# Last two expert pairs added by one-hot matmuls, row fetch and projection of p moved into the expert loop

**Trace summary.** One profiled execution on the slowest core, in us unless ns is written; L12 is line 12 of the kernel. 1 busy time (PEld: TensorE's weight loads), 2 busy tenths in 40 slices (PEclk: granted clock), 3 DMA queues, 4 the chain that ended last, 5 costly groups with the idle time before them and its releaser, 6 DMA issues.

```text
span 1190.0 us, 14406 instructions
## 1 busy us (share of the span) xinstructions
PE 1093.3 (92%) x5734; PEld 588.0 (49%) x5734; DVE 357.9 (30%) x730; ACT 234.2 (20%) x546; POOL 116.4 (10%) x147
## 2 busy tenths in 40 slices
PE   7999999999899787789999989999999988778898
PEld 5434445547555444444444644344764555444443
DVE  1124125534631111112531314332463211111251
ACT  3231223222100000003442122332210000000330
POOL 9100120000211111101000000100011111110000
PEclk9999999999999999899999999999999998999999
DMA  9911101015999999996721231500689999999711
GB/s 294 327 72 71 71 1 72 1 53 213 368 418 420 421 421 420 419 383 249 283 90 70 87 117 44 167 1 18 218 324 389 418 421 421 421 420 418 286 62 44
DMA packets 66361, 280.02 MB, mean 235 GB/s; under 512 B 11083, under 2 KB 14395, under 8 KB 40712
## 3 DMA queue, kind: packets, MB, share of 16 engines
q1 hardware_dynamic: 52472, 252.00, 54.4%
q0 software_dynamic: 10016, 17.39, 4.1%
q10 hardware_dynamic: 3824, 9.96, 2.2%
HBM read 271.33 MB, written 24.18 MB: 248 GB/s over the span
## 4 chain that ended last, share of the span: by engine, by line
PE 68%; DMA 26%; DVE 3%; ACT 1%; SPq 1%; issue 1%; POOLq 0%; ACTq 0%
DMA ring<-in_moe_w_up_dram 23%; PE psum_banks L1598 11%; PE psum_banks L527 10%; PE psum_banks L1912 9%; PE psum_banks L457 8%; PE psum_banks L933 5%; PE psum_banks L1624 4%; PE psum_banks L925 4%; PE psum_banks L944 2%; PE psum_banks L537 2%; DMA ring<-in_ple_w_gate_dram 2%; PE psum_banks L637 2%; PE psum_banks L442 1%; PE psum_banks L1334 1%; PE psum_banks L1367 1%; PE psum_banks L583 1%
## 5 line engine op out<-in xcount | busy, mean ns | idle before, releaser
L1598 PE MATMUL psum_banks<-ring,work 128*64 128x256 f32 x1952 | 237.6, 397 | 47.9 <-DMA ring<-in_moe_w_up_dram 36.1
L1598 PEld LDWEIGHTS psum_banks<-ring,work 128*64 128x64 f32 x1952 | 159.2, 143 | 132.1 <-issue 70.9
L1624 PE MATMUL psum_banks<-ring,work 128*64 128x512 f32 x512 | 118.6, 605 | 5.3 <-DMA ring<-in_moe_w_down_dram 2.1
L527 PE MATMUL psum_banks<-ring,aT 128*128 128x512 f32 x256 | 115.2, 607 | 3.4 <-DMA ring<-in_even_w_in_dram 3.4
L1912 PE MATMUL psum_banks<-ring,aT 128*128 128x512 f32 x256 | 111.3, 593 | 3.9 <-DMA ring<-in_ple_w_gate_dram 3.9
L457 PE MATMUL psum_banks<-ring,work 128*128 128x512 f32 x208 | 92.5, 603 | 0.8 <-ACT work L1135 0.8
L1641 DVE TENSOR_TENSOR work<-work,psum_banks 128x256 f32<-128x256 f32 x32 | 13.5, 421 | 243.6 <-ACT work L1660 243.5
L527 PEld LDWEIGHTS psum_banks<-ring,aT 128*128 128x128 f32 x256 | 49.0, 195 | 62.5 <-issue 62.5
L1560 POOL DMA_INDIRECT aT<-x_rows,x_row x30 | 30.6, 1020 | 490.3 <-DVE y_row L1535 270.5
L1912 PEld LDWEIGHTS psum_banks<-ring,aT 128*128 128x128 f32 x256 | 48.0, 190 | 61.7 <-issue 61.7
L1660 ACT ACTIVATE work<-psum_banks 128x256 f32<-128x256 f32 x32 | 12.3, 383 | 312.5 <-PE psum_banks L1598 312.5
(11 more groups left out here) (295 smaller groups left out, 1114.3 us busy)
## 6 DMA issues: line engine op xcount, KB each, us to landing
ring<-in_moe_w_down_dram SPq DMA_DIRECT2D x64, 1024.0 KB, 24.0
ring<-in_moe_w_up_dram SPq DMA_DIRECT2D x62, 1024.0 KB, 24.2
ring<-in_moe_w_gate_dram SPq DMA_DIRECT2D x60, 1024.0 KB, 25.5
ring<-in_even_w_in_dram SPq DMA_DIRECT2D x10, 1024.0 KB, 18.9
ring<-in_ple_w_gate_dram SPq DMA_DIRECT2D x8, 1024.0 KB, 18.0
ring<-in_odd_w_in_dram SPq DMA_DIRECT2D x7, 1024.0 KB, 11.8
ring<-in_even_w_out_dram SPq DMA_DIRECT2D x4, 1024.0 KB, 12.3
x_rows<-work ACTq DMA_DIRECT2D x8, 512.0 KB, 5.1
```

The costliest lines, as they stand in the source:

```text
L527: last = pe.matmul(PS[:, bank, :], aT[:, c, P * t:P * (t + 1)], slot(n0 + c // 4, 4)[:, c % 4, :], start=(c == 0), stop=(c == KC - 1))
L1598: last = pe.matmul(PS[CAP * e:CAP * (e + 1), 4, FE * part:FE * (part + 1)], xT[:, q, c, CAP * e:CAP * (e + 1)], weights(l, it, q, 2 * part ...
L1624: last = pe.matmul(PS[CAP * e:CAP * (e + 1), 6 + n, :], hidT[:, q, f, CAP * e:CAP * (e + 1)], weights(l, it, q, 4 + e)[:, f, HALF * n:HALF ...
```

**Timings so far.**

- median of 3 runs: 1191.19 us (1189.3 to 1193.14)
- profiled execution: 1191.75 us, span 1190.0 us
- TensorE (PE) matmul busy: 1093.3 us, 92%
- VectorE (DVE) / ScalarE (ACT) / GpSimd (POOL) busy: 357.9 / 234.2 / 116.4 us
- DMA moved: 280.02 MB, mean 235 GB/s
- mean granted TensorE clock: 0.981
- L1598 gate and up, PE: 237.6 us busy, 47.9 us idle before
- L1890 projection of p, PE, in the first layer: 14.00 us busy
- L1912 gate of the embedding, PE: 111.3 us busy, 3.9 us idle before

**Computes.**

```python
def hierarchical_moe(x, w_coarse, b_coarse, w_fine, b_fine, w_gate, w_up, w_down):
    ...
    top_v, top_i = lax.top_k(fine, TOP_K)
    p_e = jax.nn.softmax(top_v, axis=-1) * p_g
    expert_id = g_idx[:, None] * EXPERTS_PER_GROUP + top_i
    combine = jnp.einsum('tk,tke->te', p_e, jax.nn.one_hot(expert_id, N_EXPERTS, dtype=jnp.float32))
    h = jax.nn.silu(jnp.einsum('td,edf->tef', x, w_gate)) * jnp.einsum('td,edf->tef', x, w_up)
    h = h * combine.astype(h.dtype)[..., None]
    return jnp.einsum('tef,efd->td', h, w_down)

for i in range(DEPTH):                       # DEPTH = 2
    ...                                      # mixer, h = h + mix
    m = rmsnorm(h, norm_ffn[i]).reshape(B * S, D)
    h = h + hierarchical_moe(m, ...).reshape(B, S, D)
    gate = jax.nn.sigmoid(rmsnorm(h, ple_norm[i]) @ ple_w_gate[i])
    h = h + gate * (p[i] @ ple_w_proj[i])    # p[i] is 512 x 256
```

**Patch.**

- The rows of the last four experts (pairs 14 and 15) are no longer scattered to `y_rows`. A one-hot matrix with the routing weights (`wpairT`) multiplies their result in SBUF, into PSUM, and VectorE adds that to `h`. `y_rows` is zeroed once at the start, and rows of those experts get weight zero when the rest is added.
- The rows of tile 0 are requested once pair 13 is stored, those of tile 1 once pair 15's transposes are done; tile 0's are added inside the last pair.
- The transposes and the projection of p run inside pairs 7 to 14, one or two of its eight parts in each; its weights have a place of their own and are loaded in the loop. Pairs 7 to 15 are written out instead of looped.
- A fourth weight block of the third pair is loaded outside the ring, before the expert loop.
- The square and the normed rows of the embedding's norm go to another place.

```diff
-        extra = (area(0, 8), area(8, 16), aflat[:, 2 * D:4 * D])
+        extra = (area(0, 8), area(8, 16), aflat[:, 2 * D:4 * D], area(52, 60))
...
+        def tail_dve(dve, chain, l):
+            u = 3 * l + 2
+            last_add_dve(dve, l, 0)
+            xn_dve(dve, chain, u, 0)
+            copy_aT_dve(dve, u, 0)
+            for k in range(2):
+                rows_add_dve(dve, l, 1, k)
+            last_add_dve(dve, l, 1)
+            xn_dve(dve, chain, u, 1)
+            for t in (2, 3):
+                for k in range(2):
+                    rows_add_dve(dve, l, t, k)
+                if t == 2:
+                    copy_aT_dve(dve, u, 1)
+                last_add_dve(dve, l, t)
+                xn_dve(dve, chain, u, t)
+            copy_aT_dve(dve, u, 2)
+            copy_aT_dve(dve, u, 3)
...
         def router_pe(pe, l):
-            embed_pe(pe, l)
             first_rows_pe(pe, l, (1,))
-            keep_busy_pe(pe, (4, 0)[l], 2)
+            keep_busy_pe(pe, (4, 0)[l], 8)
...
+        def wpair_dve(dve, b):
+            nc.vector.tensor_tensor(wpair, sel_b[len(CHUNKS) - 1][:, :, 2 * b:2 * b + 2, :],
+                                    prob_last[:, :, 2 * b:2 * b + 2].unsqueeze(3).to_broadcast([P, NT, 2, CAP]),
+                                    ALU.mult).then_inc(w_ready, 1)
...
-            for g in range(PAIRS):
+            for g in range(PAIRS - 2):
                 if g + 3 < PAIRS:
                     x_load_pool(pool, l, g + 3)
                 y_store_pool(pool, l, g)
...
+            if proj:
+                embed_pe(pe, l)
+            for m in ms:
+                if m < 2:
+                    wpair_pe(pe, l, 1 - m)
+                project_pe(pe, l, m)
+            if not more:
+                pe.wait_ge(emb_copied, 8 * (l + 1))
+                last_rows_pe(pe, l, 0, 0)
             pe.wait_ge(hid_ready, g + 1)
...
             if more:
                 copy_xT(l, it + q, 1 - q, 1, dve)
+            else:
+                for k in range(2):
+                    rows_add_dve(dve, l, 0, k)
...
+        PROJ_PAIR = 7
+        PROJ = {8: (0,), 9: (1,), 10: (2,), 11: (3, 4), 12: (5,), 13: (6,), 14: (7,)}
...
         def y_load(eng, l, t):
-            if t < 2:
+            if t == 0:
                 for q in range(2):
-                    eng.wait_ge(y_stored[q], 16 * STEPS * (l + 1))
+                    eng.wait_ge(y_stored[q], 16 * STORES[q] * (l + 1))
+            elif t == 1:
+                eng.wait_ge(hid_turned, PAIRS * (l + 1))
             else:
-                eng.wait_ge(h_ready, NT * (3 * l + 1) + t - 1)
+                eng.wait_ge(*rows_added(l, 2 if t == 3 else 0, 1))
...
+        def last_rows_pe(pe, l, t, b):
+            if t == 0 and b == 0:
+                pe.wait_ge(w_copied, 2 * (l + 1))
+            for n in range(2):
+                if t == 0:
+                    pe.wait_ge((y_lo, y_hi)[n], PAIRS * l + PAIRS - 1 + b)
+                last = pe.matmul(PS[:, last_bank(l, t, n), :], wpairT[:, b, P * t:P * (t + 1)],
+                                 ysb[:, b, HALF * n:HALF * (n + 1)], start=(b == 0), stop=(b == 1))
+                if b == 1:
+                    last.then_inc(last_done, 1)
+
+        def last_add_dve(dve, l, t):
+            dve.wait_ge(*rows_added(l, t, 1))
+            for n in range(2):
+                dve.wait_ge(last_done, 2 * NT * l + 2 * t + n + 1)
+                part = h[:, t, HALF * n:HALF * (n + 1)]
+                nc.vector.tensor_tensor(part, part, PS[:, last_bank(l, t, n), :],
+                                        ALU.add).then_inc(h_ready if n else out_half, 1)
...
         def ple_pe(pe, l):
-            ng = first[f"pgate{l}"]
-            turn_pe(pe, 3 * l + 2, 0)
-            pe.wait_ge(emb_copied, 8 * (l + 1))
-            for x in range(4):
-                landed(pe, ng + x)
+            ng, u = first[f"pgate{l}"], 3 * l + 2
+            last_rows_pe(pe, l, 0, 1)
+            for b in range(2):
+                last_rows_pe(pe, l, 1, b)
+            keep_busy_pe(pe, 7, 10)
+            turn_pe(pe, u, 0)
+            keep_busy_pe(pe, 7, 6)
             for m in range(2 * NT):
...
+                if m < 2:
+                    for x in range(2):
+                        landed(pe, ng + 2 * m + x)
                 for c in range(KC):
...
+                if m < 2:
+                    wait_aT(pe, u, m)
+                    for b in range(2):
+                        last_rows_pe(pe, l, m + 2, b)
                 if m < NT - 1:
-                    turn_pe(pe, 3 * l + 2, m + 1)
+                    turn_pe(pe, u, m + 1)
...
+                        sp.dma_start(y_rows.rearrange("(r p) d -> p r d", p=P),
+                                     y_zero.unsqueeze(1).to_broadcast([P, 2 * NT, D])).then_inc(y_zeroed, 16)
...
+                sp.wait_ge(gateup, PAIRS * l + EXTRA_PAIR + 1)
+                sp.dma_start(pproj, a["ple_w_proj"][l].rearrange("(c p) n -> p c n", p=P)).then_inc(extra_loaded, 16)
...
-                over_sp(sp, l)
-                while n < first[f"pgate{l}"] + 4:
-                    if n == first[f"pgate{l}"] + 2:
-                        for t in range(2):
-                            y_load(sp, l, t)
+                y_load(sp, l, 0)
+                for x in range(4):
+                    if x == 2:
+                        over_sp(sp, l)
+                        y_load(sp, l, 1)
                     load(n)
                     n += 1
-                sp.wait_ge(rows_loaded_y[1], 32 * (l + 1))
+                y_load(sp, l, 2)
+                y_load(sp, l, 3)
...
-                project_pe(pe, l)
-                keep_busy_pe(pe, 4, 6)
                 ple_pe(pe, l)
```

More of the change, by code:

```diff
@@ L389, in norm_dve @@
                 add(t)
[L390 to L393, removed]
+                if u == 0:
                     xn_dve(dve, chain, u, t)
@@ L1327, in build @@
         mostf = rt(1)
+        kept = rt(2 * NT).rearrange("p (t k) -> p t k", t=NT)
+        share = rt(2 * LAST * NT).rearrange("p (t e k) -> p t e k", t=NT, e=LAST)
         LOGIT_BANK = ((0, 1), (4, 4))
@@ L1459, in router_tail_dve @@
                                               op0=ALU.mult, op1=ALU.add))
+            chain.step(v.tensor_scalar(kept, rk, float((EXPERTS - LAST) * CAP), None, ALU.is_lt))
+            chain.step(v.tensor_tensor(share, one[:, :, :, EXPERTS - LAST:EXPERTS].rearrange("p t k e -> p t e k"),
+                                       prob[:, :, :].unsqueeze(2).to_broadcast([P, NT, LAST, 2]), ALU.mult))
             chain.link(v.tensor_scalar(flat, flat, -float(EXPERTS * CAP), None, ALU.add))
             chain.step(v.tensor_copy(late_src[:, :], flat))
-            chain.link(v.tensor_scalar(rnd, flat, 0.0, None, ALU.is_ge))
-            chain.link(v.tensor_tensor(rnd, rnd, row1[:, :], ALU.mult))
-            v.tensor_scalar(late_dst[:, :], rnd, -1.0, None, ALU.add).then_inc(pos_ready, 1)
+            chain.step(v.tensor_tensor(prob_rows[:, :, :], prob[:, :, :], kept, ALU.mult))
+            chain.link(v.tensor_reduce(prob_last[:, :, :], share, AX.X, ALU.add))
+            wpair_dve(dve, 1)
+        def wpair_dve(dve, b):
+            nc.vector.tensor_tensor(wpair, sel_b[len(CHUNKS) - 1][:, :, 2 * b:2 * b + 2, :],
+                                    prob_last[:, :, 2 * b:2 * b + 2].unsqueeze(3).to_broadcast([P, NT, 2, CAP]),
+                                    ALU.mult).then_inc(w_ready, 1)
         def router_act(act, chain, l):
-            act.wait_ge(p_turned, l + 1)
-            for k in range(2):
-                nc.scalar.activation(pT[:, k, :], PS[:, 6 + k, :], ACT.Copy).then_inc(p_copied, 1)
             act.wait_ge(r_exp, l + 1)
@@ L1479, in pair_item @@
             first_two = isinstance(it, int) and it == 0
-            return first[f"moe{l}"] + k + (6 * q if first_two else (-3, 3)[q])
+            return first[f"moe{l}"] + k + (6 * q if first_two else 6 * q - len(extra))
         def is_extra(it, q, k):
@@ L1660, in pair_act @@
             nc.scalar.activation(sgate[:, q, :], PS[:, 4, 0:FE], ACT.Silu).then_inc(silu_ready, 1)
+            if isinstance(it, int) and 2 * it + q == EXTRA_PAIR:
+                act.dma_start(psb[:, :, :], a["p"][l, 0].rearrange("(t q) d -> q t d", q=P)).then_inc(p_loaded, 16)
+            if proj:
+                act.wait_ge(p_turned, l + 1)
+                for k in range(2):
+                    nc.scalar.activation(pT[:, k, :], PS[:, k, :], ACT.Copy).then_inc(p_copied, 1)
+            for m in ms:
+                project_act(act, l, m)
             act.wait_ge(down_lo, g + 1)
             if not isinstance(it, int) or g >= 2:
-                act.wait_ge(y_stored[q], 16 * (PAIRS // 2 * l + it))
+                act.wait_ge(y_stored[q], 16 * (STORES[q] * l + it))
             nc.scalar.activation(ysb[:, q, 0:HALF], PS[:, 6, :], ACT.Copy).then_inc(y_lo, 1)
         STEPS = PAIRS // 2
```

(95 more changed lines are left out.)

138 lines of the change are left out of this document (78 added, 60 removed).

**Outcome.** Run time stayed within half a per cent, up by 0.31%.

The changed kernel takes 1194.99 us (median of 6 runs, 1193.82 to 1197.06) against 1190.88 us for the kernel before on the same chip. The ratio is 1.0031, with a 95% interval of [1.0016, 1.0046]: slower by 4.1 us, where 1186.2 us, 4.7 us less, was forecast. The profiled execution has a span of 1193.6 us against 1190.0 us.

What follows compares the result with a forecast made beforehand. The full weight stream (420 GB/s) was taken to bound the expert loop, and TensorE the gap-free gates. Per layer 9.4 - 7.0 = 2.4 us net, 4.8 us in all, other changes zero or absorbed: 1186.2 us, range 1179 to 1193.

Steps and rivals of the forecast that it cites:

- The tail's gain: Tail, last result copy to first gate matmul: 18.4 us becomes about 9 us, 9.4 us gained per layer if gate weights land by 549.
- The forecast's own sum: Whole kernel: 9.4 us gained minus 7.0 us paid is 2.4 us net per layer, 4.8 us in all.
- The price of the one-hot matmuls of tiles 2 and 3: Embedding gate phase: 16 passes between gate matmuls where TensorE has no gaps, costing 7.0 us per layer.
- The projection in the loop's gaps: Expert loop from about 370 us: the projection, 14.00 us of TensorE per layer, fits into TensorE's gaps and leaves the tail.
- The loop itself should not end earlier: Expert loop: the weight stream sets the pace, the bytes swapped are traded off, so no earlier end; no gain counted.
- megabyte against megabyte: Loop's stream: one weight block out, the projection's block in; a half-megabyte scatter traded for the load of p.
- The strongest other way: Loop's end: tile 0's row read shares the full stream, its adds precede the last copy; 4 us later per layer, 1194.5 us.

**Why the prediction was wrong.**

The forecast was 4.7 us faster; the kernel became 4.1 us slower. The main cause: most of what the tail gains is paid back inside the gate phase, as forecast, and the 3.3 us that are left in two layers are less than the 7.5 us that the expert loop with its last pair loses, where the forecast had nothing. In the two profiles the path from the last down matmul to the first embedding gate matmul shrank by 8.6 and 8.3 us, the embedding gates grew by 6.78 us in each layer, and the loop with its last pair grew by 2.6 and 4.9 us. With the one-hot matmuls between the gates left out in the second layer alone (so that results of four experts are missing there) the kernel took 1187.96 us, 0.9961 of the kernel before.

**The tail's gain (forecast 9.4 us per layer, measured 8.6 and 8.3): right mechanism, slightly too large.** The scatter and the read back did leave the path, and the gate weights were not waited for. The path took 9.8 us instead of the 9.0 us forecast. TensorE's order accounts for the rest. Its timeline and that of VectorE in the changed kernel:

```profile
541.58 5.42 PE L1953 MATMUL psum_banks<-work 128*128 128x512 f32 x12
546.84 2.39 PE L491 MATMUL psum_banks<-ident 128*128 128x128 f32 x20
549.07 1.04 PE L467 MATMUL psum_banks<-ident,work 128*128 128x128 f32 x8
```

```profile
544.12 1.28 DVE L1964 TENSOR_TENSOR h_res<-h_res,psum_banks 128x512 f32<-128x512 f32 x2 [1.72 <-PE psum_banks L1953]
547.14 0.75 DVE L389 TENSOR_SCALAR work<-h_res,rstd 128x1024 f32<-128x1024 f32 x1
```

Tile 0 is normed at 547.89, and its transposes begin at 549.07, behind 20 filler matmuls: 1.2 us. The forecast's own sum gives 4.8 us for both layers, which from 1191.19 us is 1186.4 us and not 1186.2 us.

**The price of the one-hot matmuls of tiles 2 and 3 (forecast 7.0 us per layer, measured 6.78): right.** TensorE has no gap in the gate phase, busy for 57.82 of 57.82 us before and for 64.60 of 64.60 us after. Work put there is paid in full: without these matmuls in the second layer its gate phase took 57.73 us.

**The projection in the loop's gaps: right.** TensorE's load there rose from 23.10 to 26.01 us of 30, and the stream stayed at 418 to 420 GB/s.

**"The loop itself should not end earlier", and no later either, was the step that failed: 7.5 us in both layers, 6.2 in the loops and 1.3 in the last pairs.** The prediction weighed megabyte against megabyte, as if each stood in a full stream. From first gate matmul to last up weights the DMA engines moved 96.14 MB in the first layer against 95.97 before, and 95.47 against 95.09 in the second: at 420 GB/s that is 0.4 and 0.9 us of the 2.0 and 4.2 us. The other 1.6 and 3.3 us are time in which the stream was not full. It lies in the loop's first 60 us, which moved 23.67 MB against 24.53, and 22.25 against 23.56. The window 340 to 350 us of the kernel before, of the changed kernel, and of the changed kernel without its fourth block outside the ring:

```profile
340.00:350.00 10.00, 9.57 (x82) 5.96 (x80) 2.27 (x5) 0.38 (x1) 1.01 (x1) 1.00 1.02 408
340.00:350.00 10.00, 9.65 (x80) 5.80 (x77) 1.66 (x3) 0.97 (x2) 1.01 (x1) 1.00 0.93 331
340.00:350.00 10.00, 9.65 (x82) 5.94 (x78) 1.91 (x4) 0.72 (x2) 1.01 (x1) 1.00 1.02 407
```

And what SyncE waited for between 320 and 350 us before it could ask for the next blocks (us in total, times, longest), before and after:

```profile
SPq L2024 <- PE psum_banks L1624: 11.8, 2, 6.5
SPq L2149 <- PE psum_banks L1667: 19.8, 2, 11.7
```

With a fourth block outside the ring SyncE has asked for all that the ring can hold by 330 us and then waits 11.7 us for down matmuls to free a slot. The stream ran at 331 to 357 GB/s there in all five kernels with the fourth block, and at 389 and 407 GB/s in the two without it. The loss in detail:

- The prediction balanced the half megabyte of p against the scatter of pair 14 that was dropped. The scatter was issued at 526.15, when the last up weights (issued at 505.07) had 4 us left to land; p's load stands ahead of them. In two kernels that differ only in where p is loaded, both with three blocks outside the ring, the first layer's loop is 235.06 us with p in the stream and 233.66 us without it: 1.4 us (1.3 in the second layer), near the 1.2 us that its bytes take at 420 GB/s. That it is not the 1 KB packets was seen with 4 KB packets and the same bytes, 232.57 against 232.83 us.
- It also set the projection's weights, now ahead of the last expert weights (issued at 343.43, before at 513.77), against the fourth extra block, which left the stream. With three blocks outside the ring and p loaded early the first layer's loop was 233.66 us against 230.84 us before: 2.8 us for the projection's megabyte and all else that is new in the loop. The fourth block took 2.2 us off (235.06 to 232.83): 1.4 MB less were moved, worth 3.4 us, but the stream was unfilled for 1.2 us more. Left over are 0.6 us; 2.8 + 1.4 - 2.2 are the first layer's 2.0 us.
- The one-hot matmuls of tile 0 in the last pair (1.91 us at 535.34) were left out of the sum. They stand between the up matmuls and the transposes, where TensorE used to wait 0.93 us, and cost 0.65 us per layer.
- In the second layer pair 1's row gather landed 8.4 us after its issue instead of 5.1, TensorE waited 2.4 us for it, and worked at a lower clock right after; the next up weights were then asked for at 888.61 instead of 884.97, and the stream ran at 356 GB/s from 880 to 890 us against 410 before. The lateness came from where TensorE's program is read: with 28 filler matmuls at the kernel's start, which move those reads about 7 us ahead at that point (from 871.5 to 874.5 us into the window before 868.5), the gather took 5.3 us and the second layer's loop 233.2 instead of 234.4 us; that kernel took 1192.94 us, 1.0001 of the kernel before. No step of the prediction looked at this. What the late gather costs is not settled: with it on time the second loop was 233.20 us, and with it late 233.21, 234.43 and 235.35 us in three kernels whose traffic up to there is alike. How the second layer's 4.2 us divide between it and the slots of the ring stays open.

The Trainium skill, "Runtime: NRT & Kernel Launch", section "Instruction fetch mechanics", says that programs are streamed in 16 KiB blocks by DMA and that crossing a boundary is "mostly hidden". The trace agrees on the block (0.02 MB in one packet), and TensorE had no idle time at the read itself; what it did to another queue's gather was not hidden here, 8.4 against 5.3 us. The Trainium skill's "DMA: Bandwidth & Descriptors", section "Queues, rings and completion order", has each DMA engine take turns between its queues packet by packet. That the last nine of the gather's 144 packets trickle in after 877.5 while the stream goes on fits it, but no run here shows which engine held them.

**The strongest other way, tile 0's row read slowing the last weights so that the loop ends 4 us later per layer, named the right place and the wrong mechanism.** With that read asked for after the last weights, the first layer's loop was as long (232.85 against 232.83 us), and the kernel slower (1199.21 us, 1.0058 of the kernel before), as the rows were then waited for. The adds of those rows, which it also held against the last pair, ended at 541.52, before the last result was there to be copied (541.70). That its time, 1194.5 us, is close to the 1194.99 us measured is luck.

**What to carry to other kernels.**

When work is moved off a tail, price where it lands by that stage's own limit: matmuls put between gap-free matmuls cost their full time, 6.8 us for 16 passes here, while 14 us of projection went into a stage bound by weights, whose stream kept its 418 to 420 GB/s. Of transfers, only the bytes ahead of the last needed block count, so two of equal size cancel only if both stand on the same side of it, and only where the stream is full: a block taken out of it early helps little if the ring then has no free slot to ask ahead with (331 against 408 GB/s here). Add up the small insertions as well: 0.65 us in the last pair and 1.4 us for p, in two layers, are as much as the whole net result.

**What the runs showed of the hardware that was not expected.**

- A single 0.02 MB read of TensorE's program, just ahead of a gather of 144 packets in a full stream, went with a gather of 8.0 to 8.4 us in six profiles; in the two without it there the gather took 5.1 and 5.3 us. A change that only lengthens the program can thus move a wait elsewhere.
- After that wait TensorE was slower for a while: the 16 down matmuls behind it took 5.5 us instead of 3.65 us (4.1 to 5.1 us in the five other kernels with a late gather), and the granted clock fell to 0.51, about its lower level of 1.2 GHz, as the window 880 to 885 of the changed kernel shows:

```profile
880.00:885.00 5.00, 4.36 (x16) 2.77 (x18) 1.72 (x4) 0.00 (x0) 1.05 (x2) 0.51 0.99 415
```

- The first layer's loop is steady: five kernels that ask for the same bytes ahead of the last up weights gave 232.48, 232.57, 232.64, 232.83 and 232.85 us. Differences of half a microsecond can be read from single profiles there, when the medians of whole runs, spread over 2 to 6 us, cannot show them. In the second layer this does not hold: two kernels whose code is the same up to there gave 234.43 and 235.35 us.
